# A transformer stack in fp32 products: first weight tile in two halves, a third output tile begun early, the last layer's sum in the dense format

## What was changed

The first weight unit is loaded, cast and split in two halves of four chunks; the second half's load is queued behind the next weight unit and two parts of x. In the first stage the order of products changes: tile 0 with chunks 0 and 1, then the products of tile 1 with its leading weights, chunk 2 of tile 0, the products of tile 1 with its trailing weights, chunk 2 of tile 1, and then the stair from chunk 3. The squares of x are taken later on ScalarE. The warm-up has 12 products and not 16. In the last turn of the two short attentions chunks 0 and 1 of the output stage's third tile are begun. Norm 10 has its eighth square added and its sum split on GpSimd, and TensorE takes it as two fp32r products after chunk 0 of the second MLP tile.

```diff
@@ -203,6 +203,7 @@
             return ctx.enter_context(nc.semaphore(name))
 
         w_loaded = [sem(f"w_loaded{i}") for i in range(4)]
+        w_rest_loaded, w_rest_hi, w_rest_split = sem("w_rest_loaded"), sem("w_rest_hi"), sem("w_rest_split")
         w_hi_done, w_split, unit_done = sem("w_hi_done"), sem("w_split"), sem("unit_done")
         acc_read_act, merged = sem("acc_read_act"), sem("merged")
         consts_in, mem_in, table_in, gains_in = sem("consts_in"), sem("mem_in"), sem("table_in"), sem("gains_in")
@@ -267,9 +268,9 @@
 
         def stat_count(n):
 
-            return 7 * n
-
-        kept_stats = (0, 1, 3, 5, 7, 9)
+            return 7 * n + (n > 10)
+
+        kept_stats = (0, 1, 3, 5, 7, 9, 10)
 
         def bank_of(st, side, k):
 
@@ -415,10 +416,13 @@
                 cs = slice(2 * part, 2 * part + 2)
                 sp.dma_start(xT[:, cs, :], t["xT"][:, cs, :]).then_inc(x_in[part], 16)
 
-            load(0)
+            first_half, second_half = slice(0, 4 * P), slice(4 * P, 8 * P)
+            w0 = units[0][0].rearrange("p c j -> p (c j)")
+            sp.dma_start(w_raw[:, 0, first_half], w0[:, first_half]).then_inc(w_loaded[0], 16)
             load_x(0)
             load(1)
             load_x(1)
+            sp.dma_start(w_raw[:, 0, second_half], w0[:, second_half]).then_inc(w_rest_loaded, 16)
             load(2)
             load_x(2)
             load_x(3)
@@ -450,7 +454,7 @@
             def sum_streamed(n):
 
                 pool.wait_ge(sq_summed, n)
-                for c in range(DC - 1):
+                for c in range(DC if n in kept_stats else DC - 1):
                     pool.wait_ge(sq_done, DC * n + c + 1)
                     if c == 0:
                         made = nc.gpsimd.tensor_copy(sq_sum[:, :], sq[:, 0, :])
@@ -468,6 +472,10 @@
                     if c > 1:
                         pool.wait_ge(sq_pooled, stat_count(n) + c - 1)
                     nc.gpsimd.tensor_tensor(sq_sum[:, :width], first, kept[:, c, :], ALU.add).then_inc(sq_pooled, 1)
+                split_sum(n, width)
+
+            def split_sum(n, width):
+
                 pool.wait_ge(sq_pooled, stat_count(n + 1))
                 nc.gpsimd.tensor_copy(sum_hi[:, :width], sq_sum[:, :width]).then_inc(sum_hi_done, 1)
                 pool.wait_ge(sum_hi_done, kept_stats.index(n) + 1)
@@ -538,6 +546,7 @@
                 sum_kept(5 + 4 * layer, sq_x, S)
             biases(2)
             sum_streamed(10)
+            split_sum(10, S)
             sum_streamed(11)
 
 
@@ -726,17 +735,26 @@
 
             logs_and_exps()
             act.wait_ge(gains_in, 16)
+            def square_x(c):
+                nc.scalar.activation(sq_x[:, c, :], xT[:, c, :], ACT.Square).then_inc(sq_done, 1)
+
+            act.wait_ge(w_loaded[0], 16)
+            nc.scalar.copy(w_hi[:, 0, :4 * P], w_raw[:, 0, :4 * P]).then_inc(w_hi_done, 1)
+            ahead[0] = 1
             for c in range(DC):
-                if c in (0, 2, 3):
-                    hi_to(max(0, c - 1))
+                if c in (2, 3):
+                    hi_to(c - 1)
+                if c == 4:
+                    act.wait_ge(w_rest_loaded, 16)
+                    nc.scalar.copy(w_hi[:, 0, 4 * P:], w_raw[:, 0, 4 * P:]).then_inc(w_rest_hi, 1)
                 if c % 2 == 0:
                     act.wait_ge(x_in[c // 2], 16)
                 lead(c, xT[:, c, :], h_hi[:, c, :], G_MIX_PRE)
-                if c == 3:
-                    for early in range(3):
-                        nc.scalar.activation(sq_x[:, early, :], xT[:, early, :], ACT.Square).then_inc(sq_done, 1)
-                if c >= 3:
-                    nc.scalar.activation(sq_x[:, c, :], xT[:, c, :], ACT.Square).then_inc(sq_done, 1)
+                if c >= 5:
+                    square_x(2 * (c - 5))
+                    square_x(2 * (c - 5) + 1)
+            square_x(6)
+            square_x(7)
             hi_to(7)
             act.wait_ge(consts_set, 3)
             statistic(0, rstd, ps[4])
@@ -1116,9 +1134,17 @@
                 return (2 * (pair % 2) + half, pair // 2 + 1) if phase == 0 else (half, 6 + pair + 1)
 
 
+            dve.wait_ge(w_hi_done, 1)
+            nc.vector.tensor_tensor(w_lo[:, 0, :4 * P], w_raw[:, 0, :4 * P], w_hi[:, 0, :4 * P].bitcast(F32),
+                                    ALU.subtract).then_inc(w_split, 1)
+            ahead[0] = 1
             for c in range(DC):
-                if c in (0, 2, 3):
-                    lo_to(max(0, c - 1))
+                if c in (2, 3):
+                    lo_to(c - 1)
+                if c == 4:
+                    dve.wait_ge(w_rest_hi, 1)
+                    nc.vector.tensor_tensor(w_lo[:, 0, 4 * P:], w_raw[:, 0, 4 * P:], w_hi[:, 0, 4 * P:].bitcast(F32),
+                                            ALU.subtract).then_inc(w_rest_split, 1)
                 trail(c, xT[:, c, :], h_hi[:, c, :], h_lo[:, c, :], G_MIX_PRE)
             n_h[0] += DC
             lo_to(7)
@@ -1409,21 +1435,45 @@
                     lead_part(k, c)
                     remainder(k, c)
 
-                done = 0
-                if st.tiles[0][0][0] == 0:
-
-                    for k, c in ((0, 0), (0, 1), (1, 0), (1, 1)):
+                def leading_weights(c):
+                    u = st.tiles[1][0][0]
+                    acc, w = bank_of(st, side[0], 1)[:, :], w_hi[:, u % 4, P * c:P * c + P]
+                    if c == 0:
+                        pe.wait_ge(w_hi_done, u + 1)
+                    mm(acc, w, rhs(c)[0], start=c == 0, stop=False)
+                    mm(acc, w, rhs(c)[1], start=False, stop=False)
+
+                def trailing_weights(c):
+                    u = st.tiles[1][0][0]
+                    pe.wait_ge(w_split, u + 1)
+                    mm(bank_of(st, side[0], 1)[:, :], w_lo[:, u % 4, P * c:P * c + P], rhs(c)[0], start=False, stop=False)
+
+                opening = st.tiles[0][0][0] == 0
+                if opening:
+
+                    for c in range(2):
                         pe.wait_ge(h_hi_done, n_h[0] - DC + c + 1)
-                        lead_part(k, c)
+                        lead_part(0, c)
                         wait_rhs(c)
-                        remainder(k, c)
-                    whole(2, 0)
-                    done = 2
-                for c in range(done, DC):
+                        remainder(0, c)
+                    leading_weights(0)
+                    leading_weights(1)
+                    pe.wait_ge(h_hi_done, n_h[0] - DC + 3)
+                    lead_part(0, 2)
+                    trailing_weights(0)
+                    trailing_weights(1)
+                    wait_rhs(2)
+                    remainder(0, 2)
+                    whole(1, 2)
+                for c in range(3 if opening else 0, DC):
                     pe.wait_ge(h_hi_done, n_h[0] - DC + c + 1)
+                    if opening and c == 4:
+                        pe.wait_ge(w_rest_split, 1)
                     lead_part(0, c)
                     lead_part(1, c)
-                    if c >= 2 and c - 2 >= (1 if done else 0):
+                    if opening and c == 3:
+                        whole(2, 0)
+                    if c >= 2:
                         whole(2, c - 2)
                     wait_rhs(c)
                     remainder(0, c)
@@ -1716,6 +1766,7 @@
                         begin_out(st_out, 0, range(4, 7))
                     if st_out and s == n + 2:
                         begin_out(st_out, 1, range(3, 7))
+                        begin_out(st_out, 2, range(0, 2))
                     if phase == 2:
                         turn(phase, s - S_LAG_T, steps, n_act[0])
                 heads[0] += steps[-1].pair_no + 1
@@ -1742,7 +1793,7 @@
                 return mh_hi[:, c, :], mh_lo[:, c, :]
 
             pe.wait_ge(ones_set, 1)
-            for _ in range(16):
+            for _ in range(12):
                 mm(ps[7][:, :P], ones[:, :], ones[:, :], start=True, stop=True)
 
             for layer in range(2):
@@ -1787,7 +1838,7 @@
                             if c == DC - 1:
                                 pe.wait_ge(o_ready, heads[0] - DC + c + 1)
                         dense(w_out[layer], h, reads_of(acc_read_act, n_act[0]), wait_o,
-                              {}, [(k, c) for k in range(2) for c in range(7)])
+                              {}, [(k, c) for k in range(2) for c in range(7)] + [(2, 0), (2, 1)])
                     else:
                         dense(down[layer], a, reads_of(acc_read_act, n_act[0]), wait_a(FC))
                     end_side(act=4)
@@ -1908,13 +1959,9 @@
             end_side(x=DC)
             n_h[0] += DC
 
-            def whole_stat():
-                add_seven(10, ps[new])()
-                add_last(10, ps[new])
-
             for hf in range(2):
                 dense(mlp_in[hf], h, reads_of(acc_read_dve, n_dve[0]), wait_h if hf == 0 else (lambda c: None),
-                      {(0, 7): whole_stat} if hf == 0 else {})
```

(1 more changed line is left out.)

## The program it belongs to

```python
def rms_norm(x, g):
    xf = x.astype(jnp.float32)
    y = xf * lax.rsqrt(jnp.mean(xf * xf, axis=-1, keepdims=True) + RMS_EPS)
    return (y * g.astype(jnp.float32)).astype(x.dtype)
...
    for i in range(DEPTH):                      # DEPTH = 2, first_block
        h = rms_norm(x, norm_mix_pre[i])
...
            proj = jnp.einsum('bsd,de->bse', h, w_in_a[j])
...
            tok = windowed_gqa(q, k, v, sink_a[j], t5_table)     # layer 1: neighbourhood_attn
        mem_out = memory_attn(qm, mk, mv)
        mixed = jnp.einsum('bse,ed->bsd', jnp.concatenate([tok, mem_out], axis=-1), w_out[i])
        x = x + rms_norm(mixed, norm_mix_post[i])
...
    for layer in range(DEPTH_2):                # DEPTH_2 = 1, second_block
...
        x = x + merged @ w_out[layer]
        h2 = rmsnorm(x, norm_mlp_g[layer])
        x = x + jnp.square(jax.nn.relu(h2 @ w_mlp_in[layer])) @ w_mlp_out[layer]
    return rmsnorm(x, norm_final_g)
```

## The kernel as it stood

| what | value |
|---|---|
| median of three runs | 1954.47 us (1953.79 to 1954.49) |
| profiled execution, its own time | 1954.53 us |
| its span | 1952.6 us |
| PE busy | 1931.3 us (99%) |
| DVE, ACT, POOL busy | 974.1, 774.8, 177.9 us |
| granted TensorE clock, mean | 0.997 |
| warm-up products at the start, L1746 | from 0.99 us, 5.36 us long |
| first product of a tile, L1396 | at 6.69 us |
| idle of PE at the ends of the two short attentions | 0.60 us at 180.18, 0.60 us at 770.02 |
| granted clock and DMA share, 6.4 to 10.0 us | 1.00, 1.03 at 420 GB/s |

### One profiled run, no edit

How to read it: one execution, slowest core, us unless ns; L and a number is a source line. 1 busy time by engine, 2 the same in 40 slices (tenths; PEclk the granted TensorE clock), 3 DMA queues, 4 the chain that set the end, 5 groups by cost and what they waited for, 6 DMA issues and landing times.

```text
span 1952.6 us, 24140 instructions
## 1 busy us (share of the span) xinstructions
PE 1931.3 (99%) x9966; PEld 1570.3 (80%) x9966; DVE 974.1 (50%) x1463; ACT 774.8 (40%) x1251; POOL 177.9 (9%) x194
## 2 busy tenths in 40 slices
PE   9999999999999999999999999999999999999997
PEld 7967788888887866788888887878888888888886
DVE  5675565554227266565554227343655555424522
ACT  5386433333423176443333325233763443212321
POOL 3111200000005031210000003000000010000000
PEclk9999999999999999999999999999999999999999
DMA  5421233333332320233323333331212333223322
GB/s 185 141 66 42 78 97 97 97 98 93 96 103 95 97 64 34 74 102 97 96 97 99 93 100 108 97 109 44 76 30 87 110 91 97 99 94 96 97 98 85
DMA packets 51973, 178.72 MB, mean 92 GB/s; under 512 B 6364, under 2 KB 7772, under 8 KB 51736
## 3 DMA queue, kind: packets, MB, share of 16 engines
q1 hardware_dynamic: 49512, 169.14, 27.5%
q0 software_dynamic: 2208, 7.97, 1.4%
q10 hardware_dynamic: 144, 0.06, 0.0%
HBM read 174.48 MB, written 2.66 MB: 91 GB/s over the span
## 4 chain that ended last, share of the span: by engine, by line
PE 59%; DVE 1%; ACT 0%; DMA 0%; issue 0%; DVEq 0%
PE bank L1466 15%; PE bank L1468 15%; PE bank L1467 15%; PE bank L1485 2%; PE bank L1487 1%; PE bank L1486 1%; PE bank L1710 1%; PE bank L1878 1%; PE bank L1885 1%; PE bank L1404 1%; PE bank L1838 0%; PE bank L1396 0%; PE bank L1399 0%; PE bank L1505 0%; PE bank L1506 0%; PE bank L1507 0%
## 5 line engine op out<-in xcount | busy, mean ns | idle before, releaser
L964 DVE TENSOR_TENSOR w_lo<-w_raw,w_hi 128x1024 fp32r<-128x1024 f32 (+1 forms) x326 | 406.7, 1250 | 742.0 <-ACT w_hi L557 741.9
L557 ACT CAST w_hi<-w_raw 128x1024 fp32r<-128x1024 f32 (+1 forms) x326 | 329.5, 1012 | 589.3 <-DMA w_raw<-in_w_down 133.3
L1466 PE MATMUL bank<-h_hi,w_hi 128*128 128x512 f32 x1292 | 505.2, 391 | 1.4 <-DVE h_lo L1051 1.2
L1468 PE MATMUL bank<-h_hi,w_lo 128*128 128x512 f32 x1292 | 503.3, 390 | 0.0
L1467 PE MATMUL bank<-h_lo,w_hi 128*128 128x512 f32 x1292 | 503.3, 390 | 0.0
L1466 PE MATMUL bank<-a_hi,w_hi 128*128 128x512 f32 (+1 forms) x752 | 289.4, 385 | 0.0
L1467 PE MATMUL bank<-a_lo,w_hi 128*128 128x512 f32 (+1 forms) x752 | 289.2, 385 | 0.0
L1468 PE MATMUL bank<-a_hi,w_lo 128*128 128x512 f32 (+1 forms) x752 | 289.1, 384 | 0.0
L1466 PEld LDWEIGHTS bank<-h_hi,w_hi 128*128 128x128 f32 x1292 | 243.0, 188 | 55.5 <-issue 3.1
L1468 PEld LDWEIGHTS bank<-h_hi,w_lo 128*128 128x128 f32 x1292 | 242.8, 188 | 50.7
L1467 PEld LDWEIGHTS bank<-h_lo,w_hi 128*128 128x128 f32 x1292 | 243.0, 188 | 50.4 <-issue 0.2
(11 more groups left out here) (223 smaller groups left out, 2308.2 us busy)
## 6 DMA issues: line engine op xcount, KB each, us to landing
w_raw<-in_w_gu SPq DMA_DIRECT2D x88, 512.0 KB, 3.5
w_raw<-in_w_mlp_in SPq DMA_DIRECT2D x32, 512.0 KB, 3.5
w_raw<-in_w_mlp_out SPq DMA_DIRECT2D x32, 512.0 KB, 3.6
w_raw<-in_w_down SPq DMA_DIRECT2D x32, 448.0 KB, 3.3
w_raw<-in_w_out SPq DMA_DIRECT2D x24, 512.0 KB, 3.5
w_raw<-in_w_down SPq DMA_DIRECT2D x16, 512.0 KB, 3.5
w_raw<-in_w_gates SPq DMA_DIRECT2D x16, 512.0 KB, 3.6
w_raw<-in_w_qk_b SPq DMA_DIRECT2D x14, 512.0 KB, 3.5
```

The source lines that it names most:

```text
L557: nc.scalar.copy(slot(w_hi, v), slot(w_raw, v)).then_inc(w_hi_done, 1)
L964: nc.vector.tensor_tensor(slot(w_lo, v), slot(w_raw, v), slot(w_hi, v).bitcast(F32), ALU.subtract).then_inc(w_split, 1)
L1466: mm(acc, w1, hi, start=start, stop=False)
L1468: last = mm(acc, w2, hi, start=False, stop=end)
```

## Timing with the edit

New time over old: 0.9968, so close to no change.

| what | before | after |
|---|---|---|
| median, nine executions each | 1954.46 us (1952.33 to 1957.08) | 1947.76 us (1946.34 to 1950.37) |
| ratio to before | | 0.9968, 95% interval 0.9958 to 0.9978 |
| span of the profiled execution | 1952.6 us | 1945.9 us |
| PE busy | 1931.3 us | 1927.0 us |
| start of the nineteenth product of the opening | 13.66 us | 11.65 us |

The account below looks back on a forecast made before the run. The prediction took TensorE to bound the kernel nearly everywhere, 1931.3 of 1952.6 us. Its terms, 1.8 + 1.7 + 0.3 = 3.8 us less, gave a forecast of 1950.7 us, range 1949.5 to 1952.7.

Parts of the forecast that it names:

- the opening: Start of the kernel: 18 products, not 15, ahead of chunk 3, which waits for the third weight tile; 1.8 us less.
- the last sum: Norm 10's sum: 1.71 us becomes two products, 0.45 us, but waiting for GpSimd's split gives back about 0.9; 0.3 remains.
- The ends of attention: Ends of the two short attentions: six products cover TensorE's wait for the last remainder, 0.85 us each, 1.7 us in all.
- Nothing behind these places absorbs it: Behind the three places: the gains, 3.8 us in sum, are not absorbed, as TensorE stays bound.
- The feared slower case: Before the first product: twelve warm-up products leave TensorE idle 1 us, clock falls, 5.4 us lost, 1956.1 us; chance 0.06.

## Afterwards

### Why the prediction missed the size

The main cause of the gain is that TensorE, which bounds the kernel, lost waits and slow products at three places of its own: 1.90 us in the opening, 0.89 and 0.81 us at the ends of the two short attentions, 1.25 us at the last layer's sum, 4.9 us of the 6.7 us between the two profiled executions. Another 1.6 us is one fall of TensorE's clock fewer. The prediction had 3.8 us and a range that ended 1.7 us above the measured 1947.76 us. Two things were wrong with it: the last sum was priced at 0.3 us and gave 1.25, which alone would have moved the forecast from 1950.7 to 1949.75 us, just inside the range; and the clock's falls, which carry the time below the range, were in no term.

- **The opening, predicted 1.8 us: right in the profiled execution, in part by luck.** The step was that the third weight tile's arrival holds back chunk 3, and that 18 products and not 15 would be done by then. The trace after shows 1.90 us. In four traces with the new order the third tile's cast started at 9.92, 10.28, 10.84 and 10.90 us, and the nineteenth product at 11.65, 12.00, 12.56 and 12.62: 1.72 or 1.73 us behind it each time, and the gain behind the opening was 1.90, 1.54, 0.99 and 0.93 us. So the wait is the one that the prediction named. Its size was luck in part, as the prediction took the arrival of that tile from the trace before, and in two of the three traces with half tiles it came 0.9 us later and halved the gain. The prediction also had half casts and earlier loads finish the eighteen products in time. With the order of products changed alone, and the first tile left whole, they were in time too, and the gain was 1.54 us. So half tiles and fewer warm-up products bring nothing that these runs can show.
- **The ends of attention, predicted 0.85 us twice: right.** 0.89 and 0.81 us in the full change, 0.87 and 0.88 us with that part alone. In stretches where nothing was changed the lead moved too, by up to 0.47 us, so that hundredths mean nothing here.
- **The last sum, predicted 0.3 us: this step failed.** It said that GpSimd's cast takes 1.49 us and ends the split near 1597.4 us, when TensorE has been waiting since 1596.7, which gives 0.9 us back. The cast took 0.61 us and TensorE did not wait: 1.25 us gained. The 1.49 us was the median over the other norms. In the kernel before four of the five casts of this shape began while VectorE was splitting weights and took 1.49 us; the fifth, the first row here, began with VectorE idle and took 0.62 us:

```profile
28.52 0.62 POOL L472 CAST sum_hi<-sq_sum 128x512 fp32r<-128x512 f32 x1
...
245.98 1.49 POOL L472 CAST sum_hi<-sq_sum 128x512 fp32r<-128x512 f32 x1
```

At norm 10's sum VectorE had nothing to do either. With two VectorE subtractions put beside it and nothing else changed, the cast took 1.67 us, the subtraction 2.12 us instead of 1.29, and TensorE waited 1.77 us. The median was right for the rows that it stood for and wrong for this stage.
- **"Nothing behind these places absorbs it": right,** as the lead stays between 3.60 and 3.61 us from 806 to 1207 us.
- **Left out of the sum: the clock.** TensorE's granted clock falls to 1.2 GHz for 3.4 us behind the one-column products of norm 9's turn (near 1215 us) or behind a wait of 1.80 us for attention's values (near 1284 us), in some executions and not in others, 1.6 us each. Both profiled kernels do this, and no part of the change touches those stages. Of eight traces, those of the kernel before and of the kernel with only the third output tile begun early had both falls, and the six others had one, three of them the first and three the second. Without the falls the spans would be about 1952.6 - 3.2 = 1949.4 us before and 1945.9 - 1.6 = 1944.3 us after, a difference of 5.1, close to the 4.9 of the three places. The lowest of the nine and nine executions, 1952.33 and 1946.34 us, are 6.0 apart; against the lowest of the kernel before in any group of runs, 1950.56 us, it is 4.2. The executions without a trace point the same way: of the nine of the change the three with a mean granted clock of 0.999 took 1946.34 to 1946.92 us and the one with 0.996 took 1950.37, while none of 44 executions of the kernel before in the two later groups had more than 0.998.

The parts measured alone are 0.8, 0.9 and 0.9 thousandths faster, 5.1 us together, against 6.2 us (4.3 to 8.2) for the whole: no sign of a part that moves more than its place, though intervals as wide as one part would not show a small one. Whether the change makes the falls rarer, or the nine executions after happened to have fewer, stays open. The kernel before alone had medians of 1954.46, 1953.79 and 1952.6 us in three groups of runs, a spread as large as one fall.

The feared slower case, 1 us of idle after fewer warm-up products and a clock fall of 5.4 us, did not come: the first product started at 6.04 us with no idle time before it, and the granted clock is 1.00 over the first 30 us after the change. The falls that did come, in other stretches, cost 1.6 us each, under a third of that price.

### What to carry to other kernels

Price an operation from the rows in which its neighbours do what they will do in the new place, not from the median over all its rows; where they fall into two groups, as 0.62 and 1.49 us here, ask what was running beside each. For GpSimd the question is what VectorE does meanwhile. When inputs come from memory, find the load that the next stretch waits for and put ready work ahead of that wait; starting earlier is worth nothing if the same load ends the wait. Where changes are worth one or two us in 2000, look at the granted clock of every window in both traces before giving the difference to the change.

### What the runs showed of the hardware

- A GpSimd copy of 128x512 fp32 to fp32r took 0.61 us with VectorE idle and 1.49 to 1.67 us beside a VectorE operation with two SBUF inputs. The subtraction behind it took 2.12 to 2.35 us where such an operation was already running. Where the subtraction had begun first it took 1.29 us, and VectorE's split, 1.23 us alone, took 1.89 to 2.37 us: in these rows whichever began later was the one held up. The Trainium skill, GPSIMD Engine Reference, section "1. Specifications", says that GpSimd's SBUF interfaces are shared with VectorE and that it contends with VectorE instructions that have two SBUF inputs. The trace agrees, 0.61 us against 1.67 us with nothing but such instructions added.
- The clock can fall while TensorE's rows show it busy: the window from 1210 to 1220 us before has PE busy 10.00 of 10.00 us and a granted clock of 0.83. What it ran just before were one-column products, 2.7 us from the start of the first (1213.54) to the next full one (1216.24). In two other traces the same products, 2.55 us long, were followed by no fall.
- The third of the opening's weight loads varied by 1 us between the three traces with the first tile in halves (its cast started at 9.92, 10.84 and 10.90 us) and by 0.3 us between the five with it whole (9.95 to 10.28 us), with the DMA engines over 0.9 busy from 5 to 12 us in all of them; whether the halves cause it is open.
